# Page numbers read just before each cache copy, one weight load moved behind a key load, and early vector work reordered, in a one-core decoder step

### What is the reference?

```python
q, k, v, iq, ik, iw, za, cu, zc, gt = jnp.split(x @ w_in, cuts, axis=-1)     # x: (tokens, 2048)
sc = indexer_scores(iq, iw, ik)                     # which keys a query may see
_, sel = lax.top_k(sc, k_top)
attn = sparse_attend(q, k[bidx, sel], v[bidx, sel], dist, valid)   # softmax over the selected keys
# running sequences: keys and values of the past come through a page table
phys = page_table[bidx_s, sel_past // PAGE_SIZE]
k_sel = jnp.where(in_past, cache_k[phys, off], k[bidx_s, sel_new])
v_sel = jnp.where(in_past, cache_v[phys, off], v[bidx_s, sel_new])
attn = sparse_attend(q, k_sel, v_sel, dist, valid)
a_br = (attn * silu(za)) @ w_att_out                # za: one of the splits of x @ w_in
mixed = sigmoid(gt[0]) * a_br + sigmoid(gt[1]) * c_br
```

### What does the change do?

On SyncE, the page numbers are no longer read into registers in two batches of 16 (`pages_of`) and kept; each is read right ahead of the copy that uses it, so for every one of the 96 copies into `vpage` and `kTs`. The load of the first `za` tile (`load_za(N_ZA)`) moves from ahead of the wait for `s_logits` 12 and `load_k(3)` to behind them. On VectorE, `combos(0)` moves from between `p_lows(1)` and `outputs_copied(1)` to the end of `s = 0`; the subtraction that makes `v_lo` moves from the end of `s = 0`, and the copy of `q_last` from the end of `s = 1`, to the end of `p_lows(1)`.

```diff
--- before.py
+++ after.py
@@ -788,20 +788,19 @@
                 load_tile(N_Q + q, CUT["q"] + q * P, (N_Q + q) % 2)
 
 
-            def pages_of(half):
-                return [[page(4 * half + b, n) for n in range(PAGES)] for b in range(4)]
-
-            def load_v(half, held, some=range(4)):
+            def load_v(half, some=range(4)):
                 for b in some:
-                    for n, v in enumerate(held[b]):
+                    for n in range(PAGES):
+                        v = page(4 * half + b, n)
                         sp.dma_start(vpage[:, b, n, :], cache_v[ds(v, 1)].rearrange("a t g d -> (a t) (g d)")
                                      ).then_inc(vpage_here, 16)
 
 
-            def load_k(k, held):
-                g = k % KVH
-                for b4 in range(4):
-                    for n, v in enumerate(held[b4]):
+            def load_k(k, some=range(4)):
+                half, g = divmod(k, KVH)
+                for b4 in some:
+                    for n in range(PAGES):
+                        v = page(4 * half + b4, n)
                         sp.dma_start(kTs[:, b4, n * P:(n + 1) * P],
                                      cache_k[ds(v, 1), g].rearrange("a d t -> (a d) t")).then_inc(kTs_here, 16)
 
@@ -843,33 +842,29 @@
             load_gate(1, 1)
             sp.wait_ge(lo_ready, GATE_FROM)
             load_gate(1, 0)
-            held = pages_of(0)
             load_gates(2)
             sp.wait_ge(bias_ready, TILES)
             sp.wait_ge(o_out, GROUPS)
-            load_v(0, held)
+            load_v(0)
             load_gates(3)
             sp.wait_ge(last_o_out, 1)
             sp.wait_ge(stored, 16 * kv_stores)
-            load_k(0, held)
+            load_k(0)
             load_v_new(0)
-            load_gates(4)
-            sp.wait_ge(s_logits, 4)
-            load_k(1, held)
-            held = pages_of(1)
-            load_gates(5)
-            sp.wait_ge(s_logits, 8)
-            load_k(2, held)
-
+            for k in range(1, 3):
+                load_gates(3 + k)
+                sp.wait_ge(s_logits, 4 * k)
+                load_k(k)
+
+            sp.wait_ge(s_logits, 12)
+            load_k(3)
             sp.wait_ge(op_lo, 7 * (GP - 2) + 7)
             load_za(N_ZA)
-            sp.wait_ge(s_logits, 12)
-            load_k(3, held)
             sp.wait_ge(s_o_out, 1)
-            load_v(1, held, (0, 1))
+            load_v(1, (0, 1))
             sp.wait_ge(op_lo, 7 * (GP - 1) + 5)
             load_za(N_ZA + 1)
-            load_v(1, held, (2, 3))
+            load_v(1, (2, 3))
             load_kind(N_CU)
             load_v_new(1)
 
@@ -1855,6 +1850,12 @@
                     else:
                         a, hi, lo = [t[:, 0:(i + 1) * P] for t in (a, hi, lo)]
                     nc.vector.tensor_tensor(lo, a, hi.bitcast(F32), ALU.subtract).then_inc(p_lo_ready, 1)
+                if s == 1:
+                    dve.wait_ge(v_hi_ready, 1)
+                    nc.vector.tensor_tensor(v_lo[:, :, :], kv[:, 0:4, KVH * DH:], v_hi[:, :, :].bitcast(F32),
+                                            ALU.subtract).then_inc(v_lo_ready, 1)
+                    nc.vector.tensor_copy(q_last[:, :].rearrange("p (h t) -> p h t", h=HEADS), qT[:, :, 4 * P:LP]
+                                          ).then_inc(q_last_ready, 1)
 
             def outputs_copied(s):
 
@@ -1947,7 +1948,7 @@
             for s in range(GROUPS):
                 if s >= 1:
                     p_lows(s)
-                    if s <= 4:
+                    if 2 <= s <= 4:
                         combos(2 * s - 2)
                     if s == GROUPS - 1:
                         dve.wait_ge(norm_here, GATE_FROM - N_IQ + 1)
@@ -1972,17 +1973,11 @@
                     link(nc.vector.reciprocal(inv_sum[:, j:j + 1], exp_sum[:, j:j + 1]))
                     nc.vector.tensor_scalar(t, t, inv_sum[:, j:j + 1], None, ALU.mult).then_inc(probs_ready, 1)
                 if s == 0:
-                    dve.wait_ge(v_hi_ready, 1)
-                    nc.vector.tensor_tensor(v_lo[:, :, :], kv[:, 0:4, KVH * DH:], v_hi[:, :, :].bitcast(F32),
-                                            ALU.subtract).then_inc(v_lo_ready, 1)
                     for k in range(1, TILES):
                         bias_of(k)
                     dve.wait_ge(bias_ready, TILES)
-                if s == 1:
-                    nc.vector.tensor_copy(q_last[:, :].rearrange("p (h t) -> p h t", h=HEADS), qT[:, :, 4 * P:LP]
-                                          ).then_inc(q_last_ready, 1)
-                if 1 <= s <= 4:
-                    combos(2 * s - 1)
+                if s <= 4:
+                    combos(max(2 * s - 1, 0))
 
             def last_scores():
```

### What did one profiled run look like?

One profiled execution on the slowest core, in us unless ns is written; L12 is line 12 of the kernel. 1 busy time (PEld: TensorE's weight loads), 2 busy tenths in 40 slices (PEclk: granted clock), 3 DMA queues, 4 the chain that ended last, 5 costly groups with the idle time before them and its releaser, 6 DMA issues.

```text
span 1464.1 us, 30174 instructions
## 1 busy us (share of the span) xinstructions
PE 1447.6 (99%) x11630; PEld 1146.6 (78%) x11630; DVE 1035.8 (71%) x1884; ACT 957.2 (65%) x1297; POOL 528.6 (36%) x510
## 2 busy tenths in 40 slices
PE   9999999999999999999999999999999999999997
PEld 9955677877777877777777777877777777888886
DVE  4254577799867887318888888586326678898978
ACT  5797765675665656667777766778866677563330
POOL 5344442443340000365555555676433443100000
PEclk9999999999999999999999999999999999999999
DMA  7334333342252765546666633333458987271313
GB/s 276 87 87 109 103 97 92 87 118 75 83 137 78 205 165 160 179 116 175 176 178 180 178 92 90 91 90 93 125 171 261 269 257 219 77 223 61 116 59 130
DMA packets 300559, 203.65 MB, mean 139 GB/s; under 512 B 11153, under 2 KB 285041, under 8 KB 299583
## 3 DMA queue, kind: packets, MB, share of 16 engines
q1 hardware_dynamic: 295271, 191.37, 46.0%
q10 hardware_dynamic: 5160, 10.48, 1.9%
HBM read 185.67 MB, written 16.87 MB: 138 GB/s over the span
## 4 chain that ended last, share of the span: by engine, by line
PE 82%; DVE 12%; ACT 4%; issue 1%; DVEq 0%; ACTq 0%; POOL 0%
PE ps L2447 49%; PE ps L2805 8%; PE ps L2876 7%; PE ps L2899 7%; PE ps L2528 3%; DVE tok L2229 1%; PE ps L2594 1%; PE ps L2909 1%; DVE sums_tmp L2242 1%; DVE sample_tmp L2241 1%; DVE half_op L2229 1%; DVE both_gates L2284 1%; PE ps L2723 1%; ACT x L1217 1%; PE ps L2713 1%
## 5 line engine op out<-in xcount | busy, mean ns | idle before, releaser
L2447 PE MATMUL ps<-x,whi 128*128 128x288 f16 (+2 forms) x4096 | 783.8, 291 | 0.0
L2447 PE MATMUL ps<-x,wlo 128*128 128x288 f16 (+2 forms) x2048 | 596.5, 291 | 0.0
L2447 PEld LDWEIGHTS ps<-x,whi 128*128 128x128 f16 x4096 | 396.9, 98 | 129.5 <-issue 8.4
L1015 POOL TENSOR_TENSOR wlo<-scaled,whi 128x1024 f16<-128x1024 f32 x166 | 360.4, 2192 | 308.1 <-ACT whi L1162 308.1
L2447 PEld LDWEIGHTS ps<-x,wlo 128*128 128x128 f16 x2048 | 200.3, 98 | 61.7
L2876 PE MATMUL ps<-b,whi 128*128 128x288 f16 x1024 | 188.2, 286 | 0.0
L2150 DVE SCALAR_TENSOR_TENSOR ps<-U,dwT,ps 128x512 f32<-128x512 f32 x232 | 175.2, 755 | 0.0
L1161 ACT ACTIVATE scaled<-raw,few 128x1024 f32<-128x1024 f32 x134 | 153.5, 1146 | 12.2 <-POOL few L1026 8.8
L1162 ACT ACTIVATE whi<-raw,few 128x1024 f16<-128x1024 f32 x134 | 152.7, 1139 | 0.0
L1023 POOL TENSOR_SCALAR fewint<-few 128x1 int32<-128x1 int32 x68 | 17.4, 256 | 371.2 <-ACT few L1147 204.5
L1147 ACT ACTIVATE few<-ps 128x1 f32<-128x1 f32 x67 | 11.4, 170 | 211.5 <-PE ps L2458 201.8
(11 more groups left out here) (376 smaller groups left out, 2171.9 us busy)
## 6 DMA issues: line engine op xcount, KB each, us to landing
raw<-in_w_in_dram SPq DMA_DIRECT2D x70, 1024.0 KB, 5.7
wo_raw<-in_w_o_dram SPq DMA_DIRECT2D x28, 1024.0 KB, 11.4
gate_raw<-in_w_in_dram SPq DMA_DIRECT2D x12, 1024.0 KB, 5.8
both_gates<-gates_dram SPq DMA_DIRECT2D x16, 576.0 KB, 6.7
early_w<-in_w_att_out_dram SPq DMA_DIRECT2D x16, 512.0 KB, 4.4
early_w<-in_w_conv_out_dram SPq DMA_DIRECT2D x16, 512.0 KB, 5.8
raw<-in_w_att_out_dram SPq DMA_DIRECT2D x16, 512.0 KB, 4.8
raw<-in_w_conv_out_dram SPq DMA_DIRECT2D x16, 512.0 KB, 6.1
```

Source lines behind the costliest of these rows:

```text
L1015: ins = nc.gpsimd.tensor_tensor(wlo16[:, buf, c], scaled[:, c], whi16[:, buf, c], ALU.subtract)
L2447: ins = mm(ps[:, bank + half, 0:width], w[b][:, k, :], x16[:, k, x, t0 + half * width:t0 + (half + 1) * width], start=(k == 0 and m == 0), ...
```

### What were the times without the change?

| what | value |
|---|---|
| time, median of 3 runs | 1465.88 us (1465.7 to 1465.89) |
| profiled execution | 1465.89 us, its span 1464.1 us |
| TensorE busy | 1447.6 us (99% of the span) |
| VectorE, ScalarE, GpSimd busy | 1035.8, 957.2, 528.6 us |
| granted TensorE clock, mean | 0.998 |
| VectorE, `p_lo` of the first group of heads | starts at 307.78 us, 1.42 us for four |
| VectorE, `v_lo` | starts at 302.85 us, 1.22 us |
| VectorE, `combos(0)`, behind that `p_lo` | 309.11 to 319.47 us |
| longest time TensorE sat idle for VectorE at one place | 1.2 us (L2723, for `qT` of L1863) |

### Faster or slower?

Slower: a run takes 1.6% more time than it did.

The changed kernel takes 1489.67 us (median of four, 1489.38 to 1490.81) against 1465.86 us before: ratio 1.0164, 95% interval 1.0146 to 1.0182, so 23.8 us slower. Its profiled execution took 1488.02 us with a span of 1486.2 us, 22.1 us longer than the span before. The mean granted TensorE clock fell from 0.998 to 0.992.

A forecast was written before the change was run, and what follows sets the result against it. TensorE, busy for 99% of the span, was taken as the bound, so its waits reach the end in full. Terms 10.5 + 0.3 + 2.2 - 0.8 = 12.2 us gave 1478 us, 0.8% slower, between 1472 and 1485.

The forecast's parts named there:

- the lower clock behind the waits: TensorE after the long wait for the first za tile: a lower clock would come on top; no size given.
- the first three key loads: Key loads on SyncE: they now end about when TensorE's products want them, costing 0.3 us in all.
- the `za` norm: Sum of squares of the first za tile: load issued 17 us later, so TensorE waits some 10.5 us.
- the VectorE order: Early reordering: combos(0) ahead of p_lo and v_lo loses 2.2 us; most of the qT wait goes, 0.8 us back.
- The way to not slower: SyncE: reads hide behind copy issue, za costs 3.5 us at most, early waits cancel: 1468 us; chance of same 0.06.

### Why the prediction of 1478 us was wrong

The direction was right, slower, and most of the places were right; the size was half of what was measured. 12.2 us was forecast (1478 us, range 1472 to 1485), 23.8 us came. Two steps failed most: the lower clock behind the waits was named and then put at nothing in the sum, and took some 4 us; and the first three key loads were put at 0.3 us, and made TensorE wait 3.1 us. The other two terms were each too small by 1.2 to 1.5 us: 10.5 us for the `za` norm (12.0 measured) and 1.4 us net for VectorE (2.6 measured). Together (4.3, 2.8, 1.5 and 1.2 us) that is, but for rounding, the 9.9 us by which the span of the profiled execution grew more than was forecast.

The main cause of the measured outcome is the read of a page number ahead of every cache copy: with this part alone the kernel took 1477.17 us against 1465.98, 11.2 us more. Moving the load of the first `za` tile behind the fourth key load, alone, cost 5.4 us (1471.34 us), both together 16.8 us (1482.82 us), and the VectorE order alone 4.0 us (1469.96 us). The vector part and the two SyncE parts sum to 20.8 us, and the whole change cost 22.8 us on the chip where it was timed again and 23.8 us at first; the intervals of the ratios are some 2.5 us to either side, so a real interaction of the parts is neither shown nor excluded.

**The za norm: step right, size nearly.** The prediction took the key copies with a read ahead of each at 1.1 us instead of 0.65, the `za` load as going out 17 us later, and TensorE as waiting 10.5 us for the norm. The trace has a spacing of about 1.14 us (16 copies in 17.47 us), a landing of 6.3 us instead of 5.7, and a wait of 12.03 us. The row of copies also began 0.9 us behind the end of the third key product that it waits for (576.81 to 577.75 us), where the forecast had it begin at once. Two slips did no harm, by luck: the terms add up to 593.5 us and not 593.7, and the 0.40 us taken for handing on the squares is, in the row of ScalarE it was read from, the engine's idle time before them; the handing on took 0.38 us (603.52 to 603.90). With the place of the load changed alone the wait was 3.29 us; the rest of the 12 comes from the reads. Each read is an instruction of 268 ns and two of 152 and 18 ns, in order with the copies on one queue, and one more of 50 ns stands ahead of each copy: 0.49 us, which is what the spacing grew by (0.65 to 1.14 us). (The Trainium skill, "DMA: Bandwidth & Descriptors", section "Latency and other measured facts", gives a `tensor_load` a floor of about 600 ns; here it took 268 ns, and the measurement decides.)

**The first three key loads: missed.** 0.3 us was forecast for them together. TensorE waited 0.64 us for the first and 2.50 us for the second. The forecast used the rate of the copies and left out the queue in front of them: since the first key load ended late, the two 1 MB gate loads behind it went out together, within 2.07 us, where they had gone out over 5.33 us before; the first key copy right behind them took 3.46 us to issue, where it had taken 1.83, and the load took 20.71 us, the one before it 18.14. The kernel before, the gate loads and the second key load, then its first copy alone:
```profile
515.89 5.33 SPq L817 DMA_DIRECT2D gate_raw<-in_w_in_dram  x2
521.41 9.96 SPq L805 DMA_DIRECT2D kTs<-in_cache_k_dram  x16
...
521.41 1.83 SPq L805 DMA_DIRECT2D kTs<-in_cache_k_dram  x1
```
and the changed kernel:
```profile
526.34 20.71 SPq L804 DMA_DIRECT2D kTs<-in_cache_k_dram  x16
...
526.34 3.46 SPq L804 DMA_DIRECT2D kTs<-in_cache_k_dram  x1
```
With the reads alone and with both SyncE parts the same load took 20.82 and 20.86 us, behind gate loads issued within 1.99 and 2.05 us. (In the kernel before, the third key load also stood behind two gate loads issued within 1.94 us, had an issue of 3.59 us and took 13.65 us.) That the large loads hold up the small copy is read from these timelines; no run took them away. If it is so, a late queue loses time twice, once by its own length and once by bunching what follows.

**The VectorE order: direction right, size too small.** The forecast had 2.2 us lost and 0.8 us won back. `combos(0)` took 10.9 us and not 7 to 10, and all that stood behind it was late. In the kernel before it had taken 10.4 us (309.11 to 319.47 us); reckoned with that, the loss would have come out near 3 us. The changed kernel:
```profile
308.80 2.27 DVE L1878 CAST comb<-comb_tmp 128x576 f16<-128x576 f32 x1
311.11 2.57 DVE L1879 TENSOR_TENSOR comb<-comb_tmp,comb 128x576 f16<-128x576 f32 x1
...
317.48 1.42 DVE L1852 TENSOR_TENSOR p_lo<-ps,p_hi 128x256 fp32r<-128x256 f32 x4 [0.15 <-DVE comb L1885]
318.81 1.22 DVE L1855 TENSOR_TENSOR v_lo<-kv,v_hi 128x1024 fp32r<-128x1024 f32 x1
```
The first two of these take 0.46 and 0.76 us elsewhere; both ran while GpSimd did this:
```profile
308.14 4.92 POOL L1010 TENSOR_TENSOR wlo<-scaled,whi 128x1024 f16<-128x1024 f32 x2 [3.52 <-ACT whi L1157]
```
The second ends 0.6 us after GpSimd's. This overlap was there before too, on other instructions of the same call (2.02 and 2.58 us instead of 0.75 and 0.76), so it is not a cost of the change but was part of the length to reckon with. That GpSimd slows them is argued from the overlap and no run took it away; the Trainium skill, "GPSIMD Engine Reference", section "Key points", says that the two engines share their SBUF interfaces and contend for VectorE instructions with two SBUF inputs or in a 2-port mode, and the first of these fits the subtraction at 311.11 us. TensorE stood ready at 316.2 us and got `v_lo` at 320.0: a wait of 3.85 us, of which the vanished wait of 1.21 us pays back a third.

**The clock: not priced.** The prediction named a lower clock behind the long wait as something that would come on top, and gave it no time. It came behind three waits: 0.51 of full clock after the wait of 3.85 us, 0.54 after that of 2.50 us, 0.50 after that of 12.03 us. In a second profile of the same kernel the same stages had 0.62, 0.63 and 0.50. With TensorE kept multiplying through these waits the clock stayed at 1.00, and the time fell from 1488.73 to 1484.98 us: about 3.75 us, a sixth of the loss, with an uncertainty of the same order. In the kernels with the VectorE part alone, the moved `za` load alone, the reads alone and both SyncE parts, each with one spell at half clock, the span grew by the waits and 1.9 to 2.1 us more. (The Trainium skill, "TensorE: Matmul & The Clock Gate", section "What's actually happening", has a gate that runs the array at 1.2 GHz when it has been idle and at 2.4 GHz when it has been busy; the two levels and their order agree with this trace.) The loss varies: the second key load's waits of 2.69 us with the reads alone and of 2.71 us with both SyncE parts were followed by full clock, its waits of 2.50 and 2.66 us in the two profiles of the changed kernel by half clock. Why stays open. Timed executions of the changed kernel also spread wider (1489.38 to 1490.81 us) than those of the kernel before (1465.7 to 1465.89 us).

**The way to not slower: fell.** It held that the reads hide behind the issue of the copies. They do not: the first, second and fourth key loads took 18.14, 20.71 and 17.47 us, and had taken 9.47, 9.96 and 10.03.

The sum in hindsight, from the profiled executions, where the span grew by 22.1 us: waits of 3.85, 0.64, 2.50 and 12.03 us make 19.0 us; less the 1.21 us wait that went, 17.8 us. The remaining 4.3 us agree with the 3.75 us that the filled waits gave back, and with an estimate from the stages behind the three waits, 3.0, 3.5 and 2.0 us long at 0.51, 0.54 and 0.50 of full clock: 1.5 + 1.6 + 1.0 = 4.1 us.

### What carries over to other kernels?

A register read ahead of each copy sits on the queue that issues the copies; read the numbers in a batch at a place where nothing urgent stands behind them on that queue, and keep them, as the kernel before did. When a queue is made longer, follow all that stands behind it until it catches up: a load whose data is wanted early should not be placed behind a long row of small copies, and large loads pushed together seem to hold up the first small copy behind them. In a kernel where TensorE is never idle, price a new wait at its length and, where the clock may fall behind it (here behind all but two of the waits from 2.5 us up), 1 to 2 us more: some 4 us for three such waits, about 2 us in each kernel with one.

### What did the runs show of the hardware that I had not expected?

A program that did 140 more matmuls was 3.75 us faster, and the granted clock stayed at 1.00 through three waits. Whether a wait is followed by half clock did not depend on its length alone: 2.69 and 2.71 us without, 2.50 and 2.66 us with it, at the same place of the program. An issue of a 64 KB copy that takes 0.34 us as a rule took 3.31 to 3.46 us, in three kernels, as the first behind two 1 MB loads issued within 1.99 to 2.07 us, and the same copy 1.83 us where the two had gone out over 5.33 us.
